# First loads through one queue, and the first pass of FFN1 in another order, in a streaming encoder step

## The chip, the cores and the metric

The program runs on the 8 cores of one Trainium2 chip. Each core has a matmul engine (TensorE, "PE" in the views, "PEld" for its weight loads), a vector engine (VectorE, "DVE"), an activation engine (ScalarE, "ACT"), GpSimd ("POOL") and a sync engine ("SP"). DMAs are issued from SP's queue or from POOL's; those that convert fp32 to bf16 on the way go through POOL's. Matmuls write PSUM, which has eight banks per partition. The metric is the device time in microseconds of the slowest core.

## The reference

One layer over 4 prompts of 4096 tokens and 16 short samples of 32:

```
x = x + 0.5 * (silu(rmsnorm(x) @ W_gate) * (rmsnorm(x) @ W_up)) @ W_out      # FFN1, D = 1024, D_FF = 2816
h = rmsnorm(x); z = h @ w_in                                               # pool | q | k | v | gates
x = x + (sigmoid(g_a) * A + sigmoid(g_b) * B) @ w_out                      # pooling branch A, attention branch B
x = x + 0.5 * (silu(rmsnorm(x) @ W_gate2) * (rmsnorm(x) @ W_up2)) @ W_out2   # FFN2
```

rmsnorm is `x * rsqrt(mean(x * x) + eps) * g` over the 1024 channels of a token. The outputs are x, and the last pooling inputs, keys and values.

## The kernel before

Each core has 2240 tokens: half a prompt, 128 tokens ahead of it, and two samples. They stand in five groups of 448 (g = 0 to 4), with channels on the partitions: `X[g]` holds 8 chunks of 128 channels (`kc`) in fp32, `hT` the normalised bf16 copy. The wide weights come as 71 blocks `wst` (1 MB of fp32 in DRAM, 0.5 MB of bf16 after the load) through a ring of seven slots; blocks 0 to 21 are FFN1's, each with 128 gate and 128 up columns. FFN1 goes through its 22 blocks in quarters of 5, 5, 6 and 6: for each block and group, eight matmuls for gate, eight for up, Silu on ScalarE, the product on VectorE into `Abuf`; at the end of a quarter the output projection (L528) adds to `X`.

In the first quarter the first four blocks are the first pass: the loop runs over the groups outside and over the four blocks inside, so that a group's x is needed only when its turn comes. Group 0 alone is cut into two halves of 224 tokens, for block 0 (L585 is its norm, L594 its h).

A later group's norm is fed by `feed1` after block 0 of the group ahead: eight squares on ScalarE (L449), each with a matmul by a matrix of 1/1024 into bank 7 (L453). The matmuls wait in `lagq`; `tick(4)` lets four of them out behind block 1 and `tick(0)` the rest behind block 2. The last one calls `norm_fin`: Ln and Exp on ScalarE (L462, L464), and eight VectorE instructions that make h (L467, one per `kc`), which wait in `hq` and are let out by `drain`, three or four at a time, behind the products of the blocks.

The first loads: SP issues the constants, four pieces of X0 (halves of tokens by halves of channels), and then X1 to X4 in two halves each; X1 waits for weight block 1. POOL issues weight block 0, then waits for the first half of X0 to issue blocks 1 and 2, the identity and block 3, and waits for X2 to issue blocks 4 to 6, the pooling weights `Wpw` and `Wo`. `pump` issues as many blocks as slots are free, up to a limit; `release` frees a slot and calls it. Each queue has twelve semaphores used in turn: the thirteenth DMA of a queue waits for the first. Within an engine everything runs in the order of the code.

Of the kernel before, what the change touches and what calls it, by code (L numbers as in the profile page):

```python
# [11 lines left out]
KC = 8  # L12
# [4 lines left out]
NG = 5  # L17
# [30 lines left out]
class Prog:  # L48
    def __init__(self, nc, ndma=12):
        self.nc = nc  # L50
        self.h = {"pe": nc.tensor, "act": nc.scalar, "dve": nc.vector, "pool": nc.gpsimd, "sp": nc.sync}
        self.ndma = ndma
        self.last = {}
        self.csem = {e: nc.alloc_semaphore("c_" + e) for e in ("pe", "act", "dve", "pool")}
        self.ccount = {e: 0 for e in self.csem}
        self.dpool = {q: [[nc.alloc_semaphore("d_%s%d" % (q, i)), 0] for i in range(ndma)] for q in ("sp", "pool")}
        self.dnext = {"sp": 0, "pool": 0}
        self.seen = {e: {} for e in self.h}
        self.pending = {e: [] for e in self.h}
        self.nops = 0  # L60
        self.last_dma = None

    def add(self, eng, fn, reads=(), writes=(), dma=False, extra=(), sig=True):
# [96 lines left out]
def build():  # L160
# [226 lines left out]

    busy = [False] * NSLOT
    st = {"next": 0, "lim": 3}
    ld_extra = {1: x0[0:2]}  # L390
    ld_op = {}

    def pump():
        while st["next"] < min(NA, st["lim"]):
            i = st["next"]
            sl_ = i % NSLOT
            if busy[sl_]:
                return
            busy[sl_] = True
            w_ = 1536 if BA <= i < BB else 2048  # L400
            P.dma("pool", lambda: nc.gpsimd.dma_start(out=ring[:, 2048 * sl_:2048 * sl_ + w_], in_=wst[i, :, 0:w_]), w=[r_ring[sl_]],  # L401
                  extra=ld_extra.get(i, ()))
            ld_op[i] = P.last_dma
            st["next"] += 1
# [9 lines left out]

    pump()
# [72 lines left out]

    def ffn(which, blk0, c0s, lo, ns, key, wo_src, gcol_next, next_key, first_groups, spill, store, guard, norm_feed):
        nq = len(QUARTERS)  # L490
# [8 lines left out]

        def gate_up(j, jj, g, part=None, tk=0):  # L500
            need_h(key, g)
            w, rw = blk(blk0 + j)
# [4 lines left out]
            bg, bu = nb(FB), nb(FB)  # L507
            for half, bk in ((0, bg), (1, bu)):
                for kc in range(KC):
                    P.pe(lambda: T.matmul(ps[:, bk, 0:n], lhsT=w[:, kc, 128 * half:128 * half + 128],  # L510
                                          rhs=hT[:, kc, c0s[g] + o_:c0s[g] + o_ + n], start=(kc == 0), stop=(kc == KC - 1)),
                         r=rw + rhg[kc], w=[bank[bk]], sig=(kc == KC - 1))
            i = cnt["sl"] % 3
            cnt["sl"] += 1
            P.act(lambda: S.activation(out=slt[i][:, 0:n], in_=ps[:, bg, 0:n], func=AF.Silu), r=[bank[bg]], w=[r_sl[i]])  # L515
            P.dve(lambda: V.tensor_tensor(out=Abuf[:, jj, c0s[g] + o_:c0s[g] + o_ + n], in0=ps[:, bu, 0:n], in1=slt[i][:, 0:n],  # L516
                                          op=ALU.mult), r=[bank[bu], r_sl[i]], w=[r_A[jj][g]], extra=guard)
            tick(tk)
            drain(4 if tk else 3)

# [27 lines left out]

        load_wo(0)
        for qi, js in enumerate(QUARTERS):  # L550
            if qi == 0:
                head = js[:first_groups]
                for g in range(NG):
                    for hi, j in enumerate(head):
                        if which == 1 and g == 0 and hi == 0:
                            gate_up(j, 0, g, 0)
                            gate_up(j, 0, g, 1)
                        else:
                            gate_up(j, j - js[0], g, None, 4 if which == 1 and hi == 1 else 0)
                        if norm_feed is not None:  # L560
                            norm_feed(g, hi)
# [41 lines left out]

    def feed1(g, hi):
        if g + 1 < NG:
            if hi == 0:
                for kc in range(KC):
                    norm_sq("n1", g + 1, kc, 0, GW, C_G1, True)

    ffn(1, 0, C0, full, fn, "n1", wo1, C_G2, "n2", 4, True, False, (), feed1)  # L610

# [601 lines left out]
```

How the kernel before makes its waits and increments, by code:

```python
    def add(self, eng, fn, reads=(), writes=(), dma=False, extra=(), sig=True):  # L63
# [31 lines left out]
        if dma:  # L95
            slot = self.dpool[eng][self.dnext[eng] % self.ndma]
            self.dnext[eng] += 1
            if slot[1] > 0 and waits.get(slot[0].num, (None, 0))[1] < slot[1]:
                waits[slot[0].num] = (slot[0], slot[1])
        sn = self.seen[eng]
        for k in sorted(waits):
            s, v = waits[k]
            if sn.get(k, 0) >= v:
                continue
            E.wait_ge(s, v)
            sn[k] = v
        inst = fn()
        if dma:
            slot[1] += 16
            inst.then_inc(slot[0], 16)
            o.sem, o.semval = slot[0], slot[1]
        elif o.sig:
            self.ccount[eng] += 1
            inst.then_inc(self.csem[eng], 1)
            o.cnt = self.ccount[eng]
        if dma:
            self.last_dma = o
```

## Time and profile before

| | |
|---|---|
| median of 3 runs | 1618.06 us (1492.36 to 1643.72) |
| profiled execution | 1493.88 us, its span 1492.8 us |
| spans of the eight cores | 1487.2 to 1492.8 us |
| TensorE busy | 1444.9 us, 97% of the span |
| VectorE, ScalarE, GpSimd busy | 42%, 26%, 9% |
| chain that ended last | TensorE 90%, DMA 2%, VectorE 2% |

All times below are microseconds from the first instruction of the slowest core. A timeline row has the start, the duration, the engine, the line, what is written from what, the count (x8), and in brackets the idle time ahead with what ended it. A matmul's own duration holds the way through the array (about 0.35 us); neighbours overlap, and their distance is what counts. In the DMA rows q0 is POOL's queue and q1 SP's, with packets, MB written and the share of the 16 DMA engines' time; an issue row ends with the median us from issue to landing.

### The profile page before, as it was taken

How to read it: one execution, taken by the hardware profiler on the slowest of the kernel's cores; microseconds unless marked ns; L12 is line 12 of the kernel's file. 1: busy time of each engine (PE TensorE's matmuls, PEld its weight loads, DVE VectorE, ACT ScalarE, POOL GpSimd, SP SyncE). 2: the span in 40 equal slices, each digit the busy share in tenths (PEclk: the TensorE clock that was granted, in tenths of full speed). 3: DMA queues.
4: the chain of work that ended last, by engine and by line, in shares of the span. 5: the costliest groups of instructions: out<-in, count | busy, mean ns of one | idle time of the engine just before them, and what ended most of it. 6: DMA issues, size and time to landing. Idle time of an engine off the chain costs nothing.

```text
span 1492.8 us, 23998 instructions; the slowest of 8 cores (1487.2 to 1492.8 us)
## 1 busy us (share of the span) xinstructions
PE 1444.9 (97%) x8341; PEld 789.1 (53%) x8341; DVE 623.2 (42%) x1200; ACT 393.5 (26%) x651; POOL 131.0 (9%) x202
## 2 busy tenths in 40 slices
PE   4889999999999999997999999999999999999998
PEld 2335555555555545454777555555555555555554
DVE  2333423522532286565666344475252262243235
ACT  3541011011011255555555222333101101100110
POOL 0000000000000025643000000000000000000000
PEclk9889999999999999999999999999999999999999
DMA  8805041041001242206111542205503203100005
GB/s 198 194 0 106 1 85 29 1 84 30 15 15 30 42 179 87 30 13 97 26 30 30 139 130 43 78 1 92 93 15 61 40 15 71 29 15 1 0 31 203
DMA packets 45557, 88.86 MB, mean 60 GB/s; under 512 B 25504, under 2 KB 29152, under 8 KB 44160
## 3 DMA queue, kind: packets, MB, share of 16 engines
q0 software_dynamic: 16464, 48.14, 19.1%
q1 hardware_dynamic: 28976, 39.18, 8.1%
q8 instruction: 70, 1.15, 0.3%
q14 instruction: 47, 0.39, 0.1%
HBM read 114.97 MB, written 18.38 MB: 89 GB/s over the span
## 4 chain that ended last, share of the span: by engine, by line
PE 90%; DMA 2%; DVE 2%; POOL 2%; issue 2%; ACT 1%; DVEq 0%; SPq 0%; POOLq 0%; ACTq 0%
PE ps L510 43%; PE ps L528 21%; PE ps L999 4%; PE ps L1045 4%; PE ps L1050 4%; PE ps L1066 4%; PE ps L826 2%; PE ps L1009 2%; PE ps L958 1%; DMA X<-xin 1%; PE ps L917 1%; PE ps L453 1%; DVE hT L467 1%; PE ps L762 1%; PE ps L986 0%
## 5 line engine op out<-in xcount | busy, mean ns | idle before, releaser
L510 PE MATMUL ps<-hT,ring 128*128 128x448 bf16 (+2 forms) x3536 | 667.1, 350 | 10.4 <-DVE hT L467 9.2
L510 PEld LDWEIGHTS ps<-hT,ring 128*128 128x128 bf16 x3536 | 348.6, 99 | 326.1 <-issue 31.3
L516 DVE TENSOR_TENSOR Abuf<-ps,sl 128x448 bf16<-128x448 f32 (+2 forms) x221 | 134.7, 610 | 512.6 <-PE ps L510 486.4
L528 PE MATMUL ps<-Abuf,Wo 128*128 128x448 bf16 (+1 forms) x1760 | 330.9, 347 | 0.0
L515 ACT ACTIVATE sl<-ps 128x448 bf16<-128x448 f32 (+2 forms) x221 | 117.2, 531 | 749.7 <-PE ps L510 747.5
L528 PEld LDWEIGHTS ps<-Abuf,Wo 128*128 128x128 bf16 x1760 | 172.1, 98 | 151.2 <-issue 0.2
L532 DVE SCALAR_TENSOR_TENSOR X<-ps,X 128x448 f32<-128x448 f32 (+1 forms) x320 | 195.5, 611 | 115.5 <-PE ps L528 114.1
L401 POOL DMA_DIRECT2D ring<-wst x71 | 38.0, 536 | 998.6 <-PE ps L510 642.7
L467 DVE SCALAR_TENSOR_TENSOR hT<-X,colv,rstd 128x448 bf16<-128x448 f32 (+1 forms) x112 | 72.9, 677 | 20.6 <-ACT rstd L464 20.6
L826 PE MATMUL ps<-hT,ring 128*128 128x448 bf16 (+1 forms) x320 | 63.7, 347 | 4.7 <-DVE ya L805 2.8
L999 PE MATMUL ps<-hT,ring 128*128 128x448 bf16 (+1 forms) x320 | 63.7, 342 | 2.3 <-ACT tg L1001 2.3
L1050 PE MATMUL ps<-qT,ring 128*128 128x448 bf16 (+1 forms) x320 | 63.7, 342 | 0.0
L1045 PE MATMUL ps<-hT,ring 128*128 128x448 bf16 (+1 forms) x320 | 63.7, 342 | 0.0
L1066 PE MATMUL ps<-mT,ring 128*128 128x448 bf16 (+1 forms) x320 | 63.1, 342 | 0.0
L449 ACT ACTIVATE sq<-X 128x448 bf16<-128x448 f32 (+1 forms) x80 | 45.2, 565 | 64.9 <-DVE X L1068 37.9
L923 ACT ACTIVATE PT<-ps,colv 128x1536 bf16<-128x1536 f32 (+2 forms) x34 | 49.8, 1465 | 47.2 <-PE ps L917 45.0
L1052 DVE SCALAR_TENSOR_TENSOR pb<-tb,ps 128x448 f32<-128x448 f32 (+1 forms) x40 | 23.8, 595 | 62.6 <-PE ps L1050 61.1
L826 PEld LDWEIGHTS ps<-hT,ring 128*128 128x128 bf16 x320 | 31.2, 99 | 32.0 <-issue 8.3
L1047 ACT ACTIVATE tb<-ps,hbg 128x448 f32<-128x448 f32 (+1 forms) x40 | 24.5, 612 | 89.0 <-DVE mT L1054 53.0
L1045 PEld LDWEIGHTS ps<-hT,ring 128*128 128x128 bf16 x320 | 31.3, 98 | 25.8
L1050 PEld LDWEIGHTS ps<-qT,ring 128*128 128x128 bf16 x320 | 31.3, 98 | 25.8
L1066 PEld LDWEIGHTS ps<-mT,ring 128*128 128x128 bf16 x320 | 31.3, 98 | 25.7
(106 smaller groups left out, 840.1 us busy)
## 6 DMA issues: line engine op xcount, KB each, us to landing
ring<-wst POOLq DMA_DIRECT2D x63, 512.0 KB, 5.2
Wo<-wo POOLq DMA_DIRECT2D x12, 768.0 KB, 8.6
xsp<-X SPq DMA_DIRECT2D x5, 1792.0 KB, 5.7
X<-xsp SPq DMA_DIRECT2D x5, 1792.0 KB, 18.0
X<-xin SPq DMA_DIRECT2D x8, 896.0 KB, 18.1
y_out<-X SPq DMA_DIRECT2D x6, 896.0 KB, 3.6
ring<-wst POOLq DMA_DIRECT2D x8, 384.0 KB, 8.3
Wo<-wo POOLq DMA_DIRECT2D x4, 512.0 KB, 4.9
```

Of the source, the lines that this page charges most:

```text
L467: P.dve(lambda: V.scalar_tensor_tensor(out=hT[:, kc, C0[g] + lo:C0[g] + lo + n], in0=X[g][:, kc, lo:lo + n], scalar=cv_[:, gcol + kc:gcol ...
L510: P.pe(lambda: T.matmul(ps[:, bk, 0:n], lhsT=w[:, kc, 128 * half:128 * half + 128], rhs=hT[:, kc, c0s[g] + o_:c0s[g] + o_ + n], start=(kc ...
L515: P.act(lambda: S.activation(out=slt[i][:, 0:n], in_=ps[:, bg, 0:n], func=AF.Silu), r=[bank[bg]], w=[r_sl[i]])
L516: P.dve(lambda: V.tensor_tensor(out=Abuf[:, jj, c0s[g] + o_:c0s[g] + o_ + n], in0=ps[:, bu, 0:n], in1=slt[i][:, 0:n], op=ALU.mult), r=[ban ...
L528: P.pe(lambda: T.matmul(ps[:, bk, 0:n], lhsT=Wo[b][:, jj, 128 * m:128 * m + 128], rhs=Abuf[:, jj, c0s[g]:c0s[g] + n], start=(jj == 0), sto ...
L532: P.dve(lambda: V.scalar_tensor_tensor(out=X[g][:, m, lo[g]:lo[g] + n], in0=ps[:, bk, 0:n], scalar=0.5, in1=X[g][:, m, lo[g]:lo[g] + n], o ...
L826: P.pe(lambda: T.matmul(ps[:, bk, 0:n], lhsT=w[:, kc, 128 * (m % 2):128 * (m % 2) + 128], rhs=hT[:, kc, c0:c0 + n], start=(kc == 0), stop= ...
L923: P.act(lambda: S.activation(out=pt[:, a:z, :], in_=ps[:, a:z, :], func=AF.Exp, scale=0.125, bias=cv_[:, col:col + 1]), r=[bank[x] for x i ...
L999: P.pe(lambda: T.matmul(ps[:, 6, 0:n], lhsT=w[:, kc, :], rhs=hT[:, kc, c0:c0 + n], start=(kc == 0), stop=(kc == KC - 1)), r=rw + [rh[g][kc ...
L1045: P.pe(lambda: T.matmul(ps[:, bg, 0:n], lhsT=w[:, kc, :], rhs=hT[:, kc, c0:c0 + n], start=(kc == 0), stop=(kc == KC - 1)), r=rw + [rh[g][k ...
L1050: P.pe(lambda: T.matmul(ps[:, bp, 0:n], lhsT=w[:, 8 + x, :], rhs=qT[:, x, mm0:mm0 + n], start=(x == 0), stop=(x == 7)), r=rw + r_q[c0 // 6 ...
L1066: P.pe(lambda: T.matmul(ps[:, bk, 0:n], lhsT=w[:, c, 128 * (m % 2):128 * (m % 2) + 128], rhs=mT[g][:, c, :], start=(c == 0), stop=(c == 7) ...
```

## The change

All loads of x and of the first weight blocks now go through POOL's queue, in the order X0's first half, block 0, X0's second half, block 1, X1, blocks 2 and 3, X2, X3, X4, block 4; then `Wo`, blocks 5 and 6. None of them waits for another's data by name. The identity and `Wpw` are issued behind the first pass, and the two cache copies follow the constants on SP, where nothing else stands ahead of them.

The first pass is written out by hand. Group 0 runs blocks 0 (in two halves, gate and up alternating by `kc`), 1 and 2; block 3 of group 0 comes after blocks 0 to 2 of group 1. From group 1 on, blocks 0 and 1 are one pair: for each `kc` four matmuls (gate and up of both) into four banks. The squares for the next group stand ahead of the pair, its norm matmuls right behind the pair, four slices of h behind them, the other four behind block 2. FFN2 and the rest keep their order.

```
+    def pump_to(n):
+        st["lim"] = n
+        pump()
+
+    load_x0(0)
+    pump_to(1)
+    load_x0(1)
+    pump_to(2)
+    load_x(1)
+    pump_to(4)
+    for g in range(2, NG):
+        load_x(g)
+    pump_to(5)
...
+            order = [(kc, x, half) for kc in range(KC) for x in range(len(items)) for half in range(2)]
+            if len(items) == 1 and part is None:
+                order = [(kc, 0, half) for half in range(2) for kc in range(KC)]
...
+        def first_pass1():
+            gate_multi([(0, 0)], 0, 0)
+            gate_multi([(0, 0)], 0, 1)
+            gate_multi([(1, 1)], 0)
+            feed(1)
+            tick(0)
+            gate_multi([(2, 2)], 0)
+            drain(8)
+            gate_multi([(0, 0), (1, 1)], 1)
+            gate_multi([(2, 2)], 1)
+            feed(2)
+            gate_multi([(3, 3)], 0)
+            tick(0)
+            gate_multi([(3, 3)], 1)
+            drain(8)
+            for g in range(2, NG):
+                if g + 1 < NG:
+                    feed(g + 1)
+                gate_multi([(0, 0), (1, 1)], g)
+                tick(0)
+                drain(4)
+                gate_multi([(2, 2)], g)
+                drain(8)
+                gate_multi([(3, 3)], g)
...
-                for g in range(NG):
-                    for hi, j in enumerate(head):
-                        if which == 1 and g == 0 and hi == 0:
-                            gate_up(j, 0, g, 0)
-                            gate_up(j, 0, g, 1)
-                        else:
-                            gate_up(j, j - js[0], g, None, 4 if which == 1 and hi == 1 else 0)
-                        if norm_feed is not None:
-                            norm_feed(g, hi)
```

`gate_multi` is the old `gate_up` for a list of blocks; its matmuls are L512, its Silu L519, its product L520 (before: L510, L515, L516).

POOL's queue at the start, before (`X_44` to `X_48` are X0 to X4, `ring<-wst` a weight block, in brackets the semaphores of what is waited for: `d_sp1` a DMA of SP's):

```order
L401 DMA ring<-wst 128x2048 [waits barrier_Pool_Activation_PE_DVE_SP_gather]
L401 DMA ring<-wst 128x2048 [waits d_sp1,d_sp2]
L401 DMA ring<-wst 128x2048
L420 DMA cb<-ident 128x128
L401 DMA ring<-wst 128x2048
L401 DMA ring<-wst 128x2048 [waits d_sp7,d_sp8]
L401 DMA ring<-wst 128x2048 x2
L428 DMA Wpw<-pw 128x512
L497 DMA Wo_75<-wo 128x2x1536
```

And now:

```order
L377 DMA X_44<-xin 128x4x224 [waits barrier_Pool_Activation_PE_DVE_SP_gather]
L377 DMA X_44<-xin 128x4x224
L397 DMA ring<-wst 128x2048
L377 DMA X_44<-xin 128x4x224 x2
L397 DMA ring<-wst 128x2048
L383 DMA X_45<-xin 128x1792 x2
L397 DMA ring<-wst 128x2048 x2
L383 DMA X_46<-xin 128x1792 x2
L383 DMA X_47<-xin 128x1792 [waits d_pool0]
L383 DMA X_47<-xin 128x1792 [waits d_pool1]
L383 DMA X_48<-xin 128x1792 [waits d_pool2]
```

The x loads stand between the weight blocks, and the only waits left are those for a semaphore's turn.

TensorE where group 1 begins, before (the last block of group 0, then blocks 0 and on of group 1; `c_dve` is VectorE's count, here a slice of h):

```order
L510 MATMUL ps<-hT,ring 128x448 [waits c_dve,d_pool4]
L510 MATMUL ps<-hT,ring 128x448 x15
L510 MATMUL ps<-hT,ring 128x448 [waits c_dve] x8
L510 MATMUL ps<-hT,ring 128x448 [waits c_act]
L510 MATMUL ps<-hT,ring 128x448 x15
```

And now, behind block 2 of group 0:

```order
L512 MATMUL ps<-hT,ring 128x448 [waits d_pool8]
L512 MATMUL ps<-hT,ring 128x448 x15
L512 MATMUL ps<-hT,ring 128x448 [waits c_dve]
L512 MATMUL ps<-hT,ring 128x448 x3
L512 MATMUL ps<-hT,ring 128x448 [waits c_dve]
L512 MATMUL ps<-hT,ring 128x448 x3
L512 MATMUL ps<-hT,ring 128x448 [waits c_dve]
```

Before, each of eight matmuls in a row waits for a slice; now one in four does.

VectorE in group 2, before (`Abuf` is a block's product, `hT<-X_47` a slice of group 3's h):

```order
L516 TENSOR_TENSOR Abuf<-ps,sl_61 128x448 [waits c_pe,c_act]
L516 TENSOR_TENSOR Abuf<-ps,sl_62 128x448 [waits c_pe,c_act]
L516 TENSOR_TENSOR Abuf<-ps,sl_63 128x448 [waits c_pe,c_act]
L467 SCALAR_TENSOR_TENSOR hT<-X_47,colv,rstd_64 128x448 [waits c_act,d_sp9]
L467 SCALAR_TENSOR_TENSOR hT<-X_47,colv,rstd_64 128x448 x2
L516 TENSOR_TENSOR Abuf<-ps,sl_61 128x448 [waits c_pe,c_act]
L467 SCALAR_TENSOR_TENSOR hT<-X_47,colv,rstd_64 128x448
```

And now:

```order
L520 TENSOR_TENSOR Abuf<-ps,sl_61 128x448 [waits c_pe,c_act]
L520 TENSOR_TENSOR Abuf<-ps,sl_62 128x448 [waits c_pe,c_act]
L467 SCALAR_TENSOR_TENSOR hT<-X_47,colv,rstd_64 128x448 [waits c_act,d_pool0]
L467 SCALAR_TENSOR_TENSOR hT<-X_47,colv,rstd_64 128x448 x3
L520 TENSOR_TENSOR Abuf<-ps,sl_63 128x448 [waits c_pe,c_act]
L467 SCALAR_TENSOR_TENSOR hT<-X_47,colv,rstd_64 128x448 [waits d_pool1]
L467 SCALAR_TENSOR_TENSOR hT<-X_47,colv,rstd_64 128x448 x3
L520 TENSOR_TENSOR Abuf<-ps,sl_61 128x448 [waits c_pe,c_act]
```

The first slices stand behind the second product instead of the third, and all eight ahead of the fourth.

## Rows read from the trace of the kernel before

**Rows 1.** The page's 40 slices: TensorE's busy tenths, and its granted clock.
```profile
PE   4889999999999999997999999999999999999998
PEclk9889999999999999999999999999999999999999
```

**Rows 2.** Busy time by stretch, with the granted clock and the DMA share.
```profile
core 6: us, PE busy (x) PEld busy (x) DVE busy (x) ACT busy (x) POOL busy (x), PEclk, DMA share, GB/s
26.99:33.90 6.91, 1.62 (x4) 0.53 (x5) 0.00 (x0) 2.03 (x5) 0.00 (x0) 0.77 0.99 314
43.40:62.74 19.34, 16.42 (x73) 7.43 (x73) 7.27 (x13) 9.67 (x17) 0.00 (x0) 0.91 1.02 221
62.74:82.64 19.90, 17.72 (x73) 7.59 (x73) 7.26 (x13) 9.67 (x17) 0.56 (x1) 0.83 0.27 49
134.28:1492.80 1358.52, 1340.29 (x7878) 740.86 (x7876) 582.23 (x1121) 340.47 (x554) 122.46 (x183) 1.00 0.25 53
```

**Rows 3.** Timeline of TensorE's matmuls up to the first output projection.
```profile
18.49 8.50 PE L510 MATMUL ps<-hT,ring 128*128 128x224 bf16 x48
...
34.01 4.95 PE L510 MATMUL ps<-hT,ring 128*128 128x448 bf16 x16
...
39.55 3.19 PE L510 MATMUL ps<-hT,ring 128*128 128x448 bf16 x16
43.40 0.35 PE L510 MATMUL ps<-hT,ring 128*128 128x448 bf16 x1 [0.65 <-DVE hT L467]
...
134.28 38.00 PE L528 MATMUL ps<-Abuf,Wo 128*128 128x448 bf16 x200
```

**Rows 4.** Timeline of ScalarE: squares of x, and the norm of group 1.
```profile
13.08 1.23 ACT L583 ACTIVATE sqx<-X 128x224 bf16<-128x224 f32 x4 [1.27 <-DMA X<-xin]
...
31.56 1.97 ACT L449 ACTIVATE sqx<-X 128x448 bf16<-128x448 f32 x4 [7.91 <-DMA X<-xin]
33.85 1.97 ACT L449 ACTIVATE sqx<-X 128x448 bf16<-128x448 f32 x4 [0.31 <-DMA X<-xin]
...
39.80 1.28 ACT L462 ACT_TABLE_LOAD   x1 [1.55 <-PE ps L453]
...
43.71 0.54 ACT L515 ACTIVATE sl<-ps 128x448 bf16<-128x448 f32 x1
...
49.23 3.83 ACT L449 ACTIVATE sqx<-X 128x448 bf16<-128x448 f32 x8
```

**Rows 5.** Timeline of VectorE in the same norm: slices of h, one product.
```profile
42.57 1.88 DVE L467 SCALAR_TENSOR_TENSOR hT<-X,colv,rstd 128x448 bf16<-128x448 f32 x3 [2.80 <-ACT rstd L464]
44.36 0.62 DVE L516 TENSOR_TENSOR Abuf<-ps,sl 128x448 bf16<-128x448 f32 x1
```

**Rows 6.** Timeline of TensorE, two later waits with no other work.
```profile
676.13 1.67 PE L826 MATMUL ps<-hT,ring 128*128 128x448 bf16 x8 [1.84 <-DVE vfs L726]
...
686.10 3.14 PE L826 MATMUL ps<-hT,ring 128*128 128x448 bf16 x8 [2.81 <-DVE ya L805]
```

**Rows 7.** DMA: windows 0:5, 5:10, 10:15, 30:40, 60:65, and one load at 66:67.
```profile
q1 hardware_dynamic: 361, 0.28, 39.2%
...
q0 software_dynamic: 135, 0.51, 61.7%
q1 hardware_dynamic: 432, 0.37, 37.1%
...
q1 hardware_dynamic: 1444, 1.25, 83.0%
...
q1 hardware_dynamic: 537, 3.42, 100.1%
...
q0 software_dynamic: 347, 0.84, 98.7%
...
Wo<-wo POOLq DMA_DIRECT2D x1, 512.0 KB, 5.0
```

**Rows 8.** Timeline of GpSimd: its first DMA issue.
```profile
1.56 0.67 POOL L401 DMA_DIRECT2D ring<-wst  x1 [0.86 <-POOLq L161]
```

More of the change, by code:

```diff
@@ L400, in pump @@
             w_ = 1536 if BA <= i < BB else 2048
[L401 to L403 removed]
+            P.dma("pool", lambda: nc.gpsimd.dma_start(out=ring[:, 2048 * sl_:2048 * sl_ + w_], in_=wst[i, :, 0:w_]), w=[r_ring[sl_]])
             st["next"] += 1
@@ L506, in gate_up @@
                 rhg = [[rh0[t_][kc] for t_ in ((0, 1) if part is None else (part,))] for kc in range(KC)]
[L507 to L519, printed above, removed]
+            bks = [(nb(FB), nb(FB)) for _ in items]
@@ new lines, in gate_multi @@
+            order = [(kc, x, half) for kc in range(KC) for x in range(len(items)) for half in range(2)]
+            if len(items) == 1 and part is None:
+                order = [(kc, 0, half) for half in range(2) for kc in range(KC)]
+            for kc, x, half in order:
+                w, rw = blk(blk0 + items[x][0])
+                P.pe(lambda: T.matmul(ps[:, bks[x][half], 0:n], lhsT=w[:, kc, 128 * half:128 * half + 128],
+                                      rhs=hT[:, kc, c0s[g] + o_:c0s[g] + o_ + n], start=(kc == 0), stop=(kc == KC - 1)),
+                     r=rw + rhg[kc], w=[bank[bks[x][half]]], sig=(kc == KC - 1 and (half == 1 or len(order) == 2 * KC)))
@@ new lines, in gate_multi @@
+            for x, (j, jj) in enumerate(items):
+                bg, bu = bks[x]
+                i = cnt["sl"] % 3
+                cnt["sl"] += 1
+                P.act(lambda: S.activation(out=slt[i][:, 0:n], in_=ps[:, bg, 0:n], func=AF.Silu), r=[bank[bg]], w=[r_sl[i]])
+                P.dve(lambda: V.tensor_tensor(out=Abuf[:, jj, c0s[g] + o_:c0s[g] + o_ + n], in0=ps[:, bu, 0:n], in1=slt[i][:, 0:n],
+                                              op=ALU.mult), r=[bank[bu], r_sl[i]], w=[r_A[jj][g]], extra=guard)
@@ new lines, in gate_up, with feed @@
+        def gate_up(j, jj, g):
+            gate_multi([(j, jj)], g)
+            tick(0)
+            drain(3)
+        def feed(g):
+            for kc in range(KC):
+                norm_sq("n1", g, kc, 0, GW, C_G1, True)
+        def first_pass1():
[17 more added lines that the diff above has]
+                gate_multi([(0, 0), (1, 1)], g)
+                tick(0)
+                drain(4)
+                gate_multi([(2, 2)], g)
+                drain(8)
+                gate_multi([(3, 3)], g)
@@ L549, in ffn @@
         load_wo(0)
+        pump_to(NA)
         for qi, js in enumerate(QUARTERS):
@@ L552, in ffn @@
                 head = js[:first_groups]
[L553 to L561 removed]
+                if which == 1:
+                    first_pass1()
+                else:
+                    for g in range(NG):
+                        for j in head:
+                            gate_up(j, j - js[0], g)
                 for j in head:
                     release(blk0 + j)
+                if which == 1:
+                    small_loads()
                 rest = js[first_groups:]
@@ L602, in build @@
     h_done[("n1", 0)] = True
[L604 to L610, printed above, removed]
+    ffn(1, 0, C0, full, fn, "n1", wo1, C_G2, "n2", 4, True, False, ())
     need_h("n2", NG - 2)
```

45 lines of the change are left out of this document (16 added, 29 removed).

## The prediction

> **What bounds the kernel now.** I read the page's slices, where TensorE and its clock are below nine tenths only at the start [rows 1], then the busy times by stretch, then the timelines of TensorE, ScalarE and VectorE up to 134 us, then the DMA rows. From 134.28 us on TensorE is busy for 1340.29 of 1358.52 us at a granted clock of 1.00 [rows 2], and the change moves nothing there: the same matmuls follow each other on the same banks. Whatever it is worth stands before the first output projection (L528), which starts at 134.28 us [rows 3].
>
> Up to there three things hold TensorE. (a) It can't project before 18.49 us, since x and the first weight block have to land [rows 3]. (b) From 26.99 to 33.90 us it does four matmuls of a norm: these wait for ScalarE's squares, which waited 7.91 us for X1 [rows 2, 4]. (c) Each later token group costs 19.34 to 19.90 us [rows 2], though its 72 matmuls (four blocks of 16, one norm of 8) need 13.6 us at the full rate: 16 matmuls took 3.19 us, so (3.19 - 0.35) / 15 = 0.189 us each [rows 3]. Group 1 shows why. Its norm ends at about 39.7; table load, Ln, Exp follow on ScalarE, and a second table load before the Silu at 43.71 [rows 4]. VectorE makes three slices of h from 42.57, then has to do the product of the last block, then the other five [rows 5]. TensorE, with 16 matmuls to fill the time, starts group 1 at 43.40 and takes one matmul per slice, the first for 0.35 us after a wait of 0.65 [rows 3]. Thinly fed, it also falls to the lower of its two clocks (1.2 instead of 2.4 GHz): the mean grant of the next group is 0.83 [rows 2], and at 34.01, after the thin stretch with a grant of 0.77, 16 matmuls took 4.95 us, not 3.19 [rows 2, 3].
>
> **Loads in one queue.** In the 5 us to 10 us the GpSimd queue takes 61.7% and the sync queue 37.1% of the DMA engines, so weight block 0 and x get in each other's way [rows 7]. The Trainium skill (DMA: Bandwidth & Descriptors, Queues, rings and completion order) says that each engine alternates between queues with work, packet by packet; the 61.7 and 37.1 agree. In one queue the order of issue is the order of landing, as far as two halves of X1 show it: their squares start at 31.56 and 33.85 [rows 4].
>
> Prices. A cast weight block: 0.84 MB written in 5 us, so 0.52 MB takes 3.1 us. Uncast x in long pieces: 3.42 MB in 10 us through the sync queue, so 1.84 MB takes 5.4 us. Uncast in 896 byte pieces: 1.25 MB in 5 us, so group 0 takes 7.3 us [rows 7]. No row has an uncast load through the GpSimd queue. Bounds: the 342 GB/s of the sync queue above; below, the 168 GB/s at which cast loads write. I take the upper, since a cast block reads two bytes for each one written, 336 GB/s, about what the sync queue moves: that looks like one limit. The GpSimd queue moved no packet before 5 us though it issued at 1.56 [rows 7, 8]; I keep 5.0 as start. From 5.0 of issue to landing against 3.1 of transfer for a lone block [rows 7] I add 1 us to a landing.
>
> The landings, us: x's second half 5.0 + 7.3 + 3.1 + 1 = 16.4; block 1 at 19.5; X1 at 5.0 + 7.3 + 6.2 + 5.4 + 1 = 24.9; block 2 at 28.0, block 3 at 31.1, X2 at 36.5, X3 at 41.9, X4 at 47.3, block 4 at 50.4.
>
> POOL gets twelve more issues, a 0.67 us instruction in the row [rows 8] and more for short pieces; about 10 us of them, ahead of the transfers, on an engine that has nothing else to do then. X3 and later now wait for a semaphore of the first loads; those landed by 16.4, X3's turn comes at 35.5, and behind it only X4, block 4 and Wo queue: no cost. The identity and Wpw, now behind blocks 7 to 10, are first used behind FFN1. The two cache copies stay on SP, now without X ahead of them; 0.2 MB, under 1 us of DMA time, in stretches that the 5.0 already contains.
>
> **The path, us.** Gate start: 16.4 + 1.2 (four half-width squares [rows 4]) + 0.3 = 18.0 (rounded up), against 18.49: nearly nothing, the same bytes have to come first.
> - Block 0 in two halves and block 1, in the 8.5 us of now [rows 3]: 26.5.
> - ScalarE's order puts X1's squares behind the Silu of block 1, whose gate half ends at 25.0: squares from 25.5, eight in 3.8 [rows 4], norm's last matmul out at 29.7 (X1's second half would have been needed at 27.4; it has 2.5 to spare). Before: 39.7.
> - Block 2 of group 0, at the low clock because TensorE was thinly fed: 4.9 (full clock 3.0): 34.6. Ln, Exp and two table loads end at 33.6, covered by it.
> - VectorE has the product of block 2 (0.62) ahead of the first h slice (0.68) [rows 5]: pair of group 1 starts at 36.1 (before 43.40), TensorE idle for 1.5.
> - Pair: 32 matmuls 6.05. A slice now feeds four matmuls, 0.76 us, and takes 0.61 to 0.63 [rows 5]: TensorE is no longer the faster one. Block 2: 3.0. At 45.2.
> - Block 3 of group 0, to 48.2, hides X2's squares (44.2 to 48.1); norm 1.5; block 3 of group 1: 52.7.
> - The chain Ln to Silu takes 3.9 + 0.54 [rows 4] from 49.8, then product 0.62 and slice 0.68: group 2 starts at 55.6 (before 62.74). TensorE idles for 2.9. After 2.81 us without work eight matmuls took 3.14 us, after 1.84 they took 1.67 [rows 6]: I add 1.6.
> - Groups 2 and 3, 13.6 each, group 4 without a norm 12.1, block 4 15.1: 54.4. Does the norm really hide? Counted from a group's start: norm ends 7.6, Exp 10.3, four slices 10.4 to 12.9, Silu of block 2 12.1, its product 13.5, the other slices 16.0; the next pair starts at 13.6 and wants slice 5 at 16.6. Yes, with 2 us to spare. If X3 or X4 came late, ScalarE would stand at their squares with the pair's Silus queued behind, and the banks would fill; they are wanted at 56 and 71 and land at 41.9 and 47.3. Block 4 is wanted at 97.
>
> L528 starts at 55.6 + 1.6 + 54.4 = 111.6 instead of 134.28: 22.7 us less, of which 7.1 are gained before group 2 and 15.5 after its start.
>
> The interleaving has a price of its own only if neighbouring matmuls into other banks cost more than 0.189; no row prices that order. Below: nothing, since no matmul of this width runs faster than 0.189 in the rows, and a gain would need that. Above: the 0.307 of the slow stretch at 34.01 for all 128 matmuls of the four pairs, 15 us [rows 3]. I take 0: each of these matmuls loads weights of its own in either order, and the bank changes at every block's half today without a gap.
>
> The profiled execution took 1493.88 us, its span 1492.8 and 1.1 around it. The median shown, 1618.06, lies 124 above, its lowest run is 1492.36; the forecast is for executions like the profiled one: 1493.9 - 22.7 = **1471.2 us**, 1.5% less.
>
> **The rivals.**
> - *No clock lost, earlier first packet.* Block 2 at the full clock (1.9), no fall before group 2 (1.6), first packet at 3.0 (2.0): 28.2 gained, 1465.7. For it: 1.84 us of idling cost nothing [rows 6]. Against it: low grants after each thin stretch.
> - *Uncast loads are slow in the GpSimd queue.* At 168 GB/s x and X1 take 10.9 each: block 2 lands at 37.2 and its matmuls start 7.5 later; X2 lands at 51 and waits for nobody. 1478.7. The Trainium skill (DMA: Bandwidth & Descriptors, Issuing engine by pattern) speaks for it: simple loads belong on the sync queue, whose path it calls generally faster. No run here shows it.
> - *The queue doesn't keep the order*, so that X1 lands together with X2 at 36.5: about 9 later, 1480. Against it: the 31.56 and 33.85 of X1's halves, in the sync queue.
> - *Slower than before:* uncast pieces are limited by their generation. X2 decides: from its landing to group 2 it is 8.3 us (four squares, a matmul, block 3, chain). All is lost when group 2 starts at 78.3, with X2 at 70.0: 5.5 MB of x in 70 - 6 - 12.4 = 51.6 us, 107 GB/s, under two thirds of the lower bound. At 80 GB/s it is 1511.
>
> **How the numbers follow.** Forecast 0.60 (own range 1467 to 1476), no clock lost 0.17, slow uncast 0.13, no order 0.06, slower 0.04. The range 1463 to 1482 takes in all but the last and some tails of the first. Over 2%, about what a measurement of this kernel can tell from no change, needs 29.9 us, more than even the first rival: 0.10; slower by over 2% needs 67 GB/s: 0.03; within 0.87.
>
> **What would show it.** Right: first L528 near 111; groups 2 to 4 about 13.6 apart with grant 1.00 after the first; X1's squares started by the Silu and not by a DMA. Wrong: squares waiting for X1 or X2 past 30 and 46; groups still 19 apart; a matmul mean above 0.189 in the pairs; POOL idle between issues.

## The result, and the profile of the changed kernel

The changed kernel takes 1477.34 us (median of four runs, 1476.82 to 1478.84), against 1492.36 and 1492.90 for the kernel before: ratio 0.9899, 95% interval 0.9875 to 0.9923, so 1.0% faster, and clearly so. Some executions of either kernel come out several per cent longer, with the cores of one half of the chip at a lower clock, and their times (of the kernel before 1618.06 and 1643.72) are left out here and below. The forecast was 1471.2 within 1463 to 1482: the time lies in the range, 6 us above the point. The profiled execution took 1477.62, its span 1476.6 on core 6; before it was 1492.8, also on core 6. So 16.2 of the 22.7 us forecast are there on the slowest core. Over the eight cores the median span fell from 1490.1 to 1471.0, by 19.

The page's slices (columns as in [rows 1]) show TensorE at 5 tenths in the first slice instead of 4, and at 9 in the two behind it, where 8 stood:

```profile
PE   5999999999999999998999999999999999999998
PEclk9899999999999999999999999999999999999999
```

TensorE's timeline up to the first output projection, now L564 (columns as in [rows 3]; L512 is FFN1's gate and up, L453 a norm):

```profile
19.07 8.14 PE L512 MATMUL ps<-hT,ring 128*128 128x224 bf16 x48
27.05 3.50 PE L453 MATMUL ps<-sqx,cb 128*128 128x448 bf16 x8
30.40 3.19 PE L512 MATMUL ps<-hT,ring 128*128 128x448 bf16 x16
36.61 13.95 PE L512 MATMUL ps<-hT,ring 128*128 128x448 bf16 x64 [3.02 <-DVE hT L467]
50.39 1.68 PE L453 MATMUL ps<-sqx,cb 128*128 128x448 bf16 x8
51.91 3.19 PE L512 MATMUL ps<-hT,ring 128*128 128x448 bf16 x16
58.07 9.10 PE L512 MATMUL ps<-hT,ring 128*128 128x448 bf16 x32 [2.97 <-DVE hT L467]
67.00 1.68 PE L453 MATMUL ps<-sqx,cb 128*128 128x448 bf16 x8
68.52 12.27 PE L512 MATMUL ps<-hT,ring 128*128 128x448 bf16 x64
...
115.43 4.89 PE L564 MATMUL ps<-Abuf,Wo 128*128 128x448 bf16 x25
```

The output projection starts at 115.43 instead of 134.28 [rows 3]. The stretch from 27 to 34 us in which TensorE did four matmuls [rows 2] is gone. Group 1 starts at 36.61 (before 43.40), group 2 at 58.07 (before 62.74). Two waits for the first slice of h are left, 3.02 and 2.97 us. Behind each, matmuls are slow: 32 of them take 9.10 behind the second wait, though 64 take 12.27 ten microseconds later. The busy times by stretch (columns as in [rows 2]) show that this is the clock:

```profile
36.61:58.07 21.46, 18.49 (x89) 9.00 (x90) 7.79 (x14) 11.46 (x21) 1.03 (x2) 0.90 0.83 218
58.07:67.00 8.93, 8.93 (x32) 3.87 (x33) 4.02 (x7) 2.32 (x6) 0.59 (x2) 0.67 0.81 122
67.00:80.62 13.62, 13.62 (x73) 7.04 (x72) 7.08 (x12) 9.57 (x17) 0.00 (x0) 1.00 0.19 38
115.43:1476.60 1361.17, 1342.82 (x7878) 742.51 (x7876) 581.15 (x1121) 340.59 (x554) 122.31 (x183) 1.00 0.25 53
```

The mean grant is 0.67 in the pair of group 2 and 1.00 in the group after it, which takes 13.62 us from norm to norm without a gap, as forecast; group 2 before took 19.90 at 0.83 [rows 2]. Behind the first output projection this core took 1361.2 us, 2.65 more than the 1358.52 of before.

What the two waits are made of stands in the timelines of ScalarE and VectorE (same columns, first wait):

```profile
16.28 2.41 ACT L619 ACTIVATE sqx<-X 128x224 bf16<-128x224 f32 x8 [3.02 <-DMA X<-xin]
...
26.24 3.82 ACT L449 ACTIVATE sqx<-X 128x448 bf16<-128x448 f32 x8
30.69 1.28 ACT L462 ACT_TABLE_LOAD   x1 [0.63 <-PE ps L453]
...
32.71 0.58 ACT L464 ACTIVATE rstd<-rstd 128x448 f32<-128x448 f32 x1
33.31 1.28 ACT L519 ACT_TABLE_LOAD   x1
34.60 0.54 ACT L519 ACTIVATE sl<-ps 128x448 bf16<-128x448 f32 x1
```
```profile
35.25 0.62 DVE L520 TENSOR_TENSOR Abuf<-ps,sl 128x448 bf16<-128x448 f32 x1 [7.23 <-ACT sl L519]
35.79 4.84 DVE L467 SCALAR_TENSOR_TENSOR hT<-X,colv,rstd 128x448 bf16<-128x448 f32 x8
```

X1's squares run at 26.24 without a DMA wait (before: 7.91 at 31.56 [rows 4]). But the scale of the norm, `rstd`, is ready at 33.3, and VectorE makes the first slice only at 35.79: in its order the product of block 2 stands ahead, that needs the Silu, and the Silu needs a second table load behind Ln and Exp. TensorE has done its 16 matmuls of block 2 by then.

The loads did what the diff says. In the window 35 to 40 us, with X2 and X3 on their way uncast, POOL's queue (columns as in [rows 7]) moved 1.70 MB in 5 us, 340 GB/s:

```profile
DMA packets 265, 1.70 MB, mean 340 GB/s; under 512 B 28, under 2 KB 28, under 8 KB 265
q0 software_dynamic: 265, 1.70, 97.6%
```

### The profile page after: what moved, and what is told of

It reads as the page before. It is cut to its first block, busy times and chain, and to the rows that moved or that the text cites. A ratio compares the mean times of both kernels' runs of the same rounds, so it can differ in the third digit from the quotient of the medians.

```text
span 1476.6 us, 23995 instructions; the slowest of 8 cores (1467.9 to 1476.6 us)
## 1 busy us (share of the span) xinstructions
PE 1437.0 (97%) x8341; PEld 790.1 (54%) x8341; DVE 621.7 (42%) x1200; ACT 393.1 (27%) x651; POOL 138.1 (9%) x214
## 4 chain that ended last, share of the span: by engine, by line
PE 92%; POOL 2%; issue 2%; DVE 2%; ACT 1%; DMA 1%; DVEq 0%; POOLq 0%; ACTq 0%
PE ps L512 44%; PE ps L564 21%; PE ps L1029 4%; PE ps L1096 4%; PE ps L1080 4%; PE ps L1075 4%; PE ps L856 3%; PE ps L1039 2%; PE ps L988 2%; PE ps L947 1%; PE ps L453 1%; PE ps L792 1%; DMA X<-xin 1%; DVE hT L467 1%; PE ps L1016 0%
## 5 line engine op out<-in xcount | busy, mean ns | idle before, releaser
L512 PE MATMUL ps<-hT,ring 128*128 128x448 bf16 (+2 forms) x3536 | 656.0, 349 | 6.0 <-DVE hT L467 6.0
L512 PEld LDWEIGHTS ps<-hT,ring 128*128 128x128 bf16 x3536 | 348.0, 98 | 311.8 <-issue 12.4
L520 DVE TENSOR_TENSOR Abuf<-ps,sl 128x448 bf16<-128x448 f32 (+2 forms) x221 | 134.2, 609 | 499.4 <-PE ps L512 459.2
L564 PE MATMUL ps<-Abuf,Wo 128*128 128x448 bf16 (+1 forms) x1760 | 330.9, 347 | 0.0
L519 ACT ACTIVATE sl<-ps 128x448 bf16<-128x448 f32 (+2 forms) x221 | 116.8, 531 | 740.6 <-PE ps L512 738.6
L564 PEld LDWEIGHTS ps<-Abuf,Wo 128*128 128x128 bf16 x1760 | 172.2, 98 | 151.0
L953 ACT ACTIVATE PT<-ps,colv 128x1536 bf16<-128x1536 f32 (+2 forms) x34 | 49.8, 1465 | 48.7 <-PE ps L947 46.5
```

The source lines that it names most:

```text
L512: P.pe(lambda: T.matmul(ps[:, bks[x][half], 0:n], lhsT=w[:, kc, 128 * half:128 * half + 128], rhs=hT[:, kc, c0s[g] + o_:c0s[g] + o_ + n], ...
L564: P.pe(lambda: T.matmul(ps[:, bk, 0:n], lhsT=Wo[b][:, jj, 128 * m:128 * m + 128], rhs=Abuf[:, jj, c0s[g]:c0s[g] + n], start=(jj == 0), sto ...
L953: P.act(lambda: S.activation(out=pt[:, a:z, :], in_=ps[:, a:z, :], func=AF.Exp, scale=0.125, bias=cv_[:, col:col + 1]), r=[bank[x] for x i ...
```

## The experiments

Ten runs of eight new kernels (e5 and e10 are the same kernel, e9 is the changed one again); each computes the whole reference. They were timed on three chips (e1 to e4, e5 to e8, e9 and e10), the kernel before anew on each; the ratios are to it. The last column is the first output projection's start over the eight cores: the change's place ends there, and what stands behind it is the same work in all of them.

| kernel | us | ratio to before [95%] | first output projection |
|---|---|---|---|
| before | 1492.4 to 1496.9 | 1 | 129.5 to 134.4 |
| changed | 1477.34 | 0.9899 [0.9875, 0.9923] | 111.5 to 115.4 |
| loads only (e1) | 1488.05 | 0.9959 [0.9944, 0.9975] | 125.5 to 127.6 |
| order only (e2) | 1480.06 | 0.9906 [0.9890, 0.9921] | 116.5 to 119.9 |
| no interleaving (e3) | 1483.35 | 0.9931 [0.9913, 0.9948] | 120.9 to 121.9 |
| slices first (e4) | 1466.97 | 0.9818 [0.9803, 0.9834] | 105.3 to 106.6 |
| waits filled (e5, e10) | 1472.23 | 0.9853 [0.9834, 0.9873] | 109.3 to 111.7 |
| two queues (e6) | 1491.8 | 0.9983 [0.9972, 0.9994] | 128.2 to 132.4 |
| X0 in long pieces (e7) | 1474.05 | 0.9857 [0.9840, 0.9875] | 110.9 to 113.8 |
| e4 and e7 (e8) | 1466.2 | 0.9808 [0.9792, 0.9823] | 104.5 to 106.5 |
| changed, again (e9) | 1475.93 | 0.9871 [0.9848, 0.9895] | 110.3 to 116.2 |

**The two halves of the change, each alone.** The first keeps the new loads under the old first pass, the second the old loads under the new first pass:

```
# e1: gate_multi and first_pass1 out, gate_up, feed1 and the old loop in; load_x0, load_x, pump_to as changed
# e2: gate_multi and first_pass1 as changed; SP's loads of x and POOL's waits as before
```

> The first loads of the changed kernel, with the first pass of the kernel before. If both halves of the change pay in their own stage (my theory), group 1 starts near 36 to 37 us instead of 43.40, because X1 lands near 25 instead of 31 to 33, but groups 1 to 4 still cost 19 to 20 us each with a grant of 0.8 to 0.9, and the first output projection starts at 126 to 128: about 7 us less than before, 1485 to 1487 us, ratio 0.995 to 0.996. If the loads alone carry the gain, it is near the changed kernel's 1477, ratio 0.990. If the loads carry nothing because x was hidden anyway, 1492 to 1494.

> The first loads of the kernel before, with the first pass of the changed kernel. My theory: X1 lands at 31 to 34 us as before, so the norm of group 1 ends near 36 instead of 30.4 and the pair of group 1 starts near 41 to 42 instead of 36.6; from then on everything as in the changed kernel, groups 2 to 4 at 13.6 us; first output projection at 119 to 121, 1480 to 1483 us, ratio 0.991 to 0.993. The rival that the order of the first pass is worth nothing without the new loads (squares waiting for X2 and X3 behind the weight blocks) gives 1488 or more.

Both came close to what was expected: 1488.05 (1485 to 1487) and 1480.06 (1480 to 1483), the output projection on the slowest core at 127.6 (126 to 128) and 119.9 (119 to 121). TensorE with the new loads alone (core 5), the starts of groups 1, 2 and 3:

```profile
36.49 0.35 PE L510 MATMUL ps<-hT,ring 128*128 128x448 bf16 x1 [0.65 <-DVE hT L467]
...
56.51 0.35 PE L510 MATMUL ps<-hT,ring 128*128 128x448 bf16 x1 [0.65 <-DVE hT L467]
...
75.07 0.35 PE L510 MATMUL ps<-hT,ring 128*128 128x448 bf16 x1 [0.66 <-DVE hT L467]
```

Group 1 starts as early as in the changed kernel (36.61), but the groups stay 20.0 and 18.6 us apart. With the new order alone (core 5) it is the other way round:

```profile
32.05 1.93 PE L453 MATMUL ps<-sqx,cb 128*128 128x448 bf16 x4 [6.20 <-ACT sqx L449]
...
42.73 12.27 PE L512 MATMUL ps<-hT,ring 128*128 128x448 bf16 x64 [2.41 <-DVE hT L467]
...
62.52 9.16 PE L512 MATMUL ps<-hT,ring 128*128 128x448 bf16 x32 [2.97 <-DVE hT L467]
```

The norm of X1 waits 6.20 us for squares, because X1 is late, and group 1 starts at 42.73; from there the groups are as short as in the changed kernel. So the loads bring what is gained ahead of group 1 (6 us) and the order what is gained from there on (14 us). Together they brought 15 to 18 in the two timings. The start of the first output projection, in the median over the cores, adds up better: 5.2 us earlier by the loads, 14.3 by the order, 18.7 by both.

**The pair in the old matmul order.**

```
-            if len(items) == 1 and part is None:
-                order = [(kc, 0, half) for half in range(2) for kc in range(KC)]
+            if part is None:
+                order = [(kc, x, half) for x in range(len(items)) for half in range(2) for kc in range(KC)]
```

> The changed kernel, with the blocks of a pair one behind the other instead of four matmuls for each slice of h. My theory: where a group's slices are made while TensorE waits (groups 1 and 2), the first eight matmuls go at the pace of the slices, 0.61 us each, 3.4 us lost in each; groups 3 and 4 lose about 1 us each, since the last slices come at 16.0 from the group's start; with lower clock after the thin stretches 10 to 14 us in all: 1487 to 1491 us, ratio 0.996 to 0.999. The rival that the earlier norm alone does it (the slices are ready in time) gives 1477 to 1479.

It lost 6 to 7 us, not 10 to 14: the pace of the slices costs less than thought. Group 3 on core 4:

```profile
79.98 0.35 PE L512 MATMUL ps<-hT,ring 128*128 128x448 bf16 x1 [0.19 <-DVE hT L467]
80.58 0.35 PE L512 MATMUL ps<-hT,ring 128*128 128x448 bf16 x1 [0.24 <-DVE hT L467]
81.17 4.89 PE L512 MATMUL ps<-hT,ring 128*128 128x448 bf16 x25 [0.25 <-DVE hT L467]
```

With four slices ready ahead, only three matmuls wait, 0.19 to 0.25 us each; groups 3 and 4 take 14.8 us instead of 13.6, 1.2 each. In groups 1 and 2, where all eight slices are made while TensorE takes them, it is 2.8 and 1.4 on the slowest core of each kernel, 2.4 and 2.8 in the medians over the cores (from the pair's start to the norm behind it). So of the 14 us of the new order 6 to 8 belong to interleaving. That the rest belongs to norms and slices that stand earlier is what remains; no run shows it by itself.

**The slices ahead of the product.** For groups 1 and 2 the eight slices are let out between Silu and product of the block ahead of them:

```
-        def gate_multi(items, g, part=None):
+        def gate_multi(items, g, part=None, mid=0):
...
func=AF.Silu), r=[bank[bg]], w=[r_sl[i]])
+                drain(mid)
...
-            gate_multi([(2, 2)], 0)
-            drain(8)
+            gate_multi([(2, 2)], 0, None, 8)
...
-            gate_multi([(3, 3)], 1)
-            drain(8)
+            gate_multi([(3, 3)], 1, None, 8)
```

> The changed kernel, with the eight slices of h for groups 1 and 2 ahead of the product of the block that runs meanwhile on VectorE. My theory: the two waits of 3.0 us ahead of the pairs of groups 1 and 2 come from VectorE's order (product, which waits for a Silu behind two table loads, ahead of the slices) and bring the lower clock in the pairs on some cores. Without them the pair of group 1 starts near 34.0 instead of 36.6 and that of group 2 about 5 earlier; no grant below 1.00 from 34 us on; first output projection on the slowest core 106 to 108; 1467 to 1470 us, ratio 0.983 to 0.985. If the clock falls for another reason (a timing of its own), only the 5 us of waits go, and low grants stay: 1472. If another wait takes its place (slices at their own pace), 1475 to 1477.

As expected: 1466.97 and 105.3 to 106.6. It is faster than both kernels, 1.8% below before and 9 to 10 us below the changed one, which was not timed beside it; the slowest core's output projection starts 9 to 10 us earlier too. TensorE and VectorE on core 1, the slowest:

```profile
34.12 12.27 PE L512 MATMUL ps<-hT,ring 128*128 128x448 bf16 x64 [0.71 <-DVE hT L467]
...
51.59 6.21 PE L512 MATMUL ps<-hT,ring 128*128 128x448 bf16 x32 [0.65 <-DVE hT L467]
...
106.06 9.24 PE L563 MATMUL ps<-Abuf,Wo 128*128 128x448 bf16 x48
```
```profile
33.29 4.85 DVE L467 SCALAR_TENSOR_TENSOR hT<-X,colv,rstd 128x448 bf16<-128x448 f32 x8 [5.45 <-ACT rstd L464]
38.07 0.61 DVE L521 TENSOR_TENSOR Abuf<-ps,sl 128x448 bf16<-128x448 f32 x1
```

The first slice now starts when the norm's scale is there (the row names L464 as what released it, and no product stands ahead). The waits are 0.71 and 0.65 instead of 3.02 and 2.97, 4.6 us less, and 64 and 32 matmuls take 12.27 and 6.21 instead of 13.95 and 9.10, 4.6 us less: together 9.2 of the 9.4 between 115.43 and 106.06. All eight cores took 12.27 and 6.21, at a grant of 1.00. The product comes 3 us after its Silu, and TensorE's 64 matmuls run through it without a gap.

**The waits filled.** Is the slowness behind the waits a cost of the wait, or of something else in the pair? Fifteen matmuls on data at hand, whose results nobody reads, stand in each of the two waits:

```
+        def fill(bk, k):
+            w, rw = blk(blk0 + 2)
+            for i in range(k):
+                P.pe(lambda: T.matmul(ps[:, bk, 0:GW], lhsT=w[:, i % KC, 0:128], rhs=hT[:, i % KC, 0:GW], start=True, stop=True),
...
+            fill(5, 15)
             gate_multi([(0, 0), (1, 1)], 1)
...
             gate_multi([(3, 3)], 1)
             drain(8)
+            fill(1, 15)
```

> The changed kernel with 15 matmuls of no use (2.8 us, into a bank that is free) in each of the two waits ahead of the pairs of groups 1 and 2, so that TensorE is busy while it waits and the pairs start when they did. Theory: the lower clock in the pairs follows from the idle 3 us. Then the pair of group 1 still starts near 36.6, but the grant from 30 to 75 us is 1.00 on all cores, the first output projection comes at 110.5 to 112 on every core (the changed kernel: 111.5 to 115.4), and the time is 1472 to 1475 us, ratio 0.986 to 0.9885. Rival: the clock falls by itself, whatever TensorE does in those 3 us: 1477 to 1479 and the same spread between cores.

It left a single time, 1473.05, so it was timed once more beside the changed kernel:

> The changed kernel with fifteen matmuls, whose results nobody reads, in each of the two waits, timed beside the changed kernel on one chip. Theory (TensorE's lower clock after the waits costs up to 4.6 us on the core that is latest, and filling the waits removes it at every core): 1472 to 1474 us, some 4 us below the changed kernel, with the pairs of groups 1 and 2 in 12.27 and 6.21 us at a grant of 1.00. Rival (the waits cost only their length, the clock falls behind any norm): within 1 us of the changed kernel.

> The changed kernel once more, unchanged: it tells what belongs to the change and what to one execution. Theory (behind the first output projection the change moves nothing; the 1361.2 us that core 6 took there instead of 1358.5 are one core of one execution): the eight cores again take a median of 1357 to 1358 us behind it, the time is 1475 to 1479, and the extra 2 to 4 us fall to another core or to none. Rival (the new start costs that core something later on): core 6 again takes 1361 or the median moves to 1359 and more.

On that chip the filled kernel took 1472.08 to 1472.61, the changed one 1474.01 to 1476.14: medians 3.7 apart, as the theory had it. TensorE of the filled kernel on core 5 (L531 is the filling):

```profile
33.04 3.00 PE L531 MATMUL ps<-hT,ring 128*128 128x448 bf16 x15
36.23 12.27 PE L512 MATMUL ps<-hT,ring 128*128 128x448 bf16 x64 [0.20 <-DVE hT L467]
...
56.02 6.21 PE L512 MATMUL ps<-hT,ring 128*128 128x448 bf16 x32
...
110.50 9.81 PE L572 MATMUL ps<-Abuf,Wo 128*128 128x448 bf16 x51
```

The pair starts no earlier (36.23 against 36.61), so the length of the wait is unchanged; only the clock is held, at a mean grant of 1.00 from 14 to 67 us on all eight cores, and the matmuls go at full rate. Without filling, the cost differs from core to core in one execution. On core 7 of the changed kernel the 64 matmuls took 12.27 and the 32 took 7.53; on core 2 13.84 and 6.21; on core 1 15.12 and 7.90; on core 6 13.95 and 9.10. It also differs from execution to execution: core 0 in the second timing of the changed kernel took 1475.1, 1469.6 and 1469.6 us, at mean grants of 0.993, 0.997 and 0.996. And core 6 in the profile of that timing, after waits of the same length, lost nothing:

```profile
36.02 12.27 PE L512 MATMUL ps<-hT,ring 128*128 128x448 bf16 x64 [3.03 <-DVE hT L467]
...
55.80 6.21 PE L512 MATMUL ps<-hT,ring 128*128 128x448 bf16 x32 [2.97 <-DVE hT L467]
```

So the waits cost up to 4.6 us of clock beside their 6.0 us of idling, and the time is that of the core on which the most came together.

The second timing also speaks to the 2.65 us behind the output projection. Over the cores of the changed kernel that stretch took 1355.7 to 1361.2, median 1357.4; run again, 1355.5 to 1359.0, median 1357.7, and core 6 took 1355.5, the least of all. In the filled kernel cores 4, 5 and 7 took 1360.7 to 1361.1. Before, the median was 1357.8. So it is a scatter between cores and executions, which hit core 6 in the first profile. There too it is mostly the clock. Two stretches of that core (columns as in [rows 2]):

```profile
550.00:570.00 20.00, 17.98 (x134) 12.26 (x132) 13.65 (x26) 11.06 (x24) 9.83 (x15) 0.91 0.33 97
680.00:700.00 20.00, 18.20 (x132) 11.54 (x133) 8.07 (x28) 11.35 (x13) 0.00 (x0) 0.83 0.06 11
```

At these grants 0.09 x 20 + 0.17 x 20 = 5.2 us of full clock are missing. The same core before had one such stretch (0.94 from 668 to 698, 1.8 us), and in the second timing, where it took 1355.5, none. The grant isn't all of it: core 1 of the filled kernel took 1357.2 at 1.00 throughout. Which core is hit, and why, stays open.

**Two queues after all.** x goes back to SP's queue, without the waits that the kernel before had; the weights stay on POOL's (the same edit stands in `load_x`):

```
-            P.dma("pool", lambda th=th, hf=hf: nc.gpsimd.dma_start(
+            P.dma("sp", lambda th=th, hf=hf: nc.sync.dma_start(
...
```

> The changed kernel with the loads of x on SP's queue, the weight blocks on GpSimd's, each queue in the same order as now and without waits for one another. Theory of the single queue: the two queues share the DMA engines, so that weight block 0 and x delay each other again and X1 lands later, near 28 to 30; the norm of group 1 ends 2 to 4 us later, 1479 to 1482 us, ratio 0.991 to 0.993. Rival: what paid was that nothing waits for another's data any more and that blocks 2 to 4 don't stand ahead of X1; the queue doesn't matter: 1476 to 1478.5.

The largest miss: 1491.8, all but 2.5 us of the gain gone. ScalarE on core 6, the squares of X0, and the DMA queues in the window 10 to 15 us:

```profile
22.46 1.23 ACT L619 ACTIVATE sqx<-X 128x224 bf16<-128x224 f32 x4 [14.06 <-DMA X<-xin]
...
32.81 2.44 ACT L619 ACTIVATE sqx<-X 128x224 bf16<-128x224 f32 x8 [7.55 <-DMA X<-xin]
```
```profile
q0 software_dynamic: 183, 0.67, 80.8%
q1 hardware_dynamic: 185, 0.17, 18.6%
```

The queues move the same number of packets, 183 and 185, and one of POOL's packets carries 3.7 KB, one of SP's 0.92 KB. So X0, in rows of 896 bytes, gets a fifth of the DMA time as long as cast weights queue beside it, and TensorE's first matmuls by a weight block start at 35.63 instead of 19.07. The Trainium skill (DMA: Bandwidth & Descriptors, Queues, rings and completion order) says that each DMA engine takes turns between queues by the packet; 183 and 185 agree. The shares of 61.7% and 37.1% that the prediction set beside this rule don't show it by themselves: they hold 135 and 432 packets [rows 7]. Only from 7 to 9 us, when both queues were at work, did those move about the same number, 70 and 73. The Trainium skill (DMA: Bandwidth & Descriptors, Issuing engine by pattern) puts simple loads on the sync queue; here that, without a wait between the queues, cost about 15 us against the one queue. The kernel before starts them at 18.49 [rows 3] with x on SP's queue too, and e2, with the first pass that e6 has, at 18.04 on core 5; in both POOL waits for halves of X0 before it issues more weights, and this wait is what e6 leaves out.

**X0 in long pieces.** The half of X0 that is loaded per DMA is cut by channels and no more by tokens, so its rows are longer; block 0 follows behind all of X0:

```
-    load_x0(0)
-    pump_to(1)
-    load_x0(1)
+    load_x0()
     pump_to(2)
```

> The changed kernel with X0 in two long pieces (7168 bytes) ahead of weight block 0, instead of four of 896 byte rows with block 0 between them. Theory: the short rows move at 230 GB/s instead of 340, and the second half of X0 is what the first matmul by a weight block waits for. Then X0 is all there by 12, block 0 by 15, TensorE starts to project near 15.5 instead of 19.07, all that follows moves by 3 to 3.5 us: 1473 to 1475 us. If the 3 us are given back later (X1's squares or block 2 then wait for their loads), 1476 to 1478.

> The two edits that put the slices of h ahead of the product, and X0 in long pieces, together. If both pay in their own stage: projection starts near 15.5, first output projection at 102 to 103, 1463 to 1465 us, ratio 0.979 to 0.981. If the earlier start only meets a later wait, 1466 to 1468 as without the long pieces.

The time came, 1474.05, but not by the expected step. ScalarE on core 7:

```profile
9.69 1.23 ACT L616 ACTIVATE sqx<-X 128x224 bf16<-128x224 f32 x4 [4.48 <-DMA X<-xin]
13.40 1.23 ACT L616 ACTIVATE sqx<-X 128x224 bf16<-128x224 f32 x4 [2.49 <-DMA X<-xin]
...
16.10 2.33 ACT L616 ACTIVATE sqx<-X 128x224 bf16<-128x224 f32 x8
```

The first 224 tokens' squares now wait for the long pieces too, the last four until 13.40 (10.47 in the changed kernel). The second half's squares wait for no DMA but for ScalarE's own order (squares of the first 224 tokens, Ln, Exp, then these), and the gate starts at 18.81, not at 15.5; over the cores at 17.4 to 19.2, in the two timings of the changed kernel at 18.2 to 19.8. Beside the second of these (1475.93) the gain is under 2 us, and the intervals of the two ratios overlap. Together with the slices first it is 1466.2, expected 1463 to 1465: 0.7 below the slices alone, which their intervals don't tell apart. Most of what long pieces save in transfer is lost again: the first half's squares wait for all of X0, and the second half's stand behind them on ScalarE.

## Why the prediction was right and wrong

The time fell inside the range, and the mechanism was the right one: the gain stands before the first output projection, ahead of group 1 through the loads (e1) and from group 1 on through the order (e2); groups 3 and 4 take 13.6 us without a gap.

Two steps failed. One is a term of the sum: what the two waits ahead of the pairs cost. The prediction had the chain from Ln to Silu covered by block 2, TensorE idle for 1.5 us ahead of group 1 and no clock lost behind it; ahead of group 2 it had 2.9 us and 1.6 of lost clock. On core 6 the waits were 3.02 and 2.97 us, and the clock behind them cost 1.7 and 2.9: 4.6 us where 1.6 was priced. For the first wait's zero no reason is given; the 1.6 rests on two waits of one core, 1.84 us long, which cost nothing, and 2.81, which did [rows 6]. On the other seven cores of that same execution eight matmuls took 2.50 to 3.02 us behind the first of these waits, 1.84 or 1.85 long; on core 0:

```profile
675.45 2.61 PE L826 MATMUL ps<-hT,ring 128*128 128x448 bf16 x8 [1.85 <-DVE vfs L726]
```

And in e2 the pair of group 1 took 12.27 on all eight cores, behind waits of 1.88 to 2.41. So the length of a wait alone doesn't tell its price here, and a price from one core is luck.

The other is the last step, from microseconds to chances. It took 2% for "about what a measurement of this kernel can tell from no change" and put 0.87 on within 2%. But the four runs of the changed kernel lie within 0.14% of each other and the ratio's interval is ±0.24%: a gain of 1.0% is plainly told from none, and so would the forecast 1.5% have been. With its two middling rivals at 1480 and 1478.7, 0.9 and 1.0% below 1493.9, the forecast's own cases said faster by a measurable amount in more than 9 of 10; the 2% hid that.

Step by step, on core 6, the terms of the 3.8 us by which L564 starts later than forecast (115.43 for 111.6):

- Gate start 18.0, measured 19.07 (+1.1). X0's last piece came as forecast (16.4; the squares start at 16.28), but eight squares were left then, not four: 2.41 instead of 1.2. First blocks and norm: 0.4 faster than forecast (-0.4).
- Norm of group 1 to pair of group 1: forecast 6.4, measured 6.2 (-0.2), from two errors that cancel, which is luck. Block 2 ran at the full clock (3.0, not 4.9); the long thin stretch ahead of it is gone, and in e2, where X1 is late and TensorE idles for 4.1 to 6.2 us before the norm, block 2 takes 3.85 to 4.75. And the ScalarE chain, which I called covered by block 2, was not: the Silu starts at 34.60, a microsecond after the matmuls end, so TensorE waits 3.02 and not 1.5.
- Pair, block 2 and block 3 behind it: 12.1 forecast, 13.8 measured (+1.7). I priced no loss of clock behind the first wait, which I had at 1.5 us. It was 3.0.
- Wait ahead of group 2: 2.9 forecast, 2.97 measured; that stretch 0.3 more in all. Its loss of clock was in the sum with 1.6 and measured 2.9 (+1.3).

1.1 - 0.4 - 0.2 + 1.7 + 0.3 + 1.3 = 3.8. With the 2.65 behind the projection, a scatter by the second timing, that makes 6.5, the difference between 22.7 and 16.2. The largest part is the clock: 3.0 us behind the waits, and most of the 2.65. Where it cost nothing, on core 6 in the second timing, L564 started at 110.28, and the forecast 111.6 was beaten.

The rivals. Slow uncast loads: no, 340 GB/s in POOL's queue (e6 shows the opposite choice, without a wait, as the dear one). A queue that doesn't keep the order, with X1 at 36.5: no, X1's squares follow the Silu and start at 26.24. Slower than before: no. No clock lost: half true, for block 2, but not behind the waits. Its 1.9 us could not all be gained: by the prediction's own chain (33.6, then 0.54, 0.62 and 0.68) the pair starts no earlier than 35.4 instead of 36.1, and the chain took longer still. That interleaved banks cost nothing was right: 64 matmuls in 12.27, so (12.27 - 0.35) / 63 = 0.189 each, as before. POOL's twelve further issues left no gap in the transfers, as priced: the DMA share was 1.01 from 14 to 36 us.

What I did not see ahead: that the two waits I listed, 1.5 and 2.9 us, were not a cost of the norm but of VectorE's order, where one product stands ahead of the slices (e4). I read the order of VectorE as given and priced it; with the two edits of e4, 9 us more were to be had.

## What to carry to other kernels

When a norm and a block's product share an engine, put what the matmul engine waits for ahead of what only frees a buffer; here that was worth 9 to 10 us on top of the 15 to 19 of the whole change. A wait of TensorE is priced with its length and with the lower clock behind it, and on many cores with that of the unluckiest core; read it on all cores, not on one. Before calling a difference too small to tell, look at how far repeated times of one kernel lie apart, here 0.14%.

## What the runs showed of the hardware

- Waits of 2.97 to 3.04 us of TensorE were followed by the lower of its two clocks on some cores and not on others of the same execution, and on core 6 in one profile of the changed kernel and not in the other: 64 matmuls took 12.27 to 15.12, 32 took 6.21 to 9.15. Waits of 1.84 and 1.85 us in the kernel before were followed by slow matmuls on seven cores of eight; waits of 1.88 to 2.41 in e2, and of 0.65 to 0.71 in e4, by none. With the waits filled by 15 matmuls the grant was 1.00 on all eight cores from 14 to 67 us. The Trainium skill (TensorE: Matmul & The Clock Gate, Part 1) says that the clock is set by how busy the engine has been; the filled kernel agrees. Why the loss differs at the same idle time stays open.
- Two queues of one core, both with work, moved the same number of packets: in e6 183 and 185 from 10 to 15 us, 202 and 203 in the next 5. With packets of 3.7 and 0.92 KB that gave them 80.8% and 18.6% of the DMA engines' time.
- POOL's queue carries uncast loads in rows of 7168 bytes as fast as SP's: 1.70 MB in 5 us against 3.42 in 10 [rows 7].
- The same 1357 us of work behind the first output projection took 1355.5 to 1361.2 on the cores of the changed kernel in its two profiles; mean grants of 0.91 and 0.83 in two stretches go with the 1361.2, 1.00 throughout with the 1355.5.
